# MLP up projection in 512-column matmuls: high weights times both activation halves

**Profile.** How to read it: one execution, slowest core, us unless ns; L and a number is a source line. 1 busy time by engine, 2 the same in 40 slices (tenths; PEclk the granted TensorE clock), 3 DMA queues, 4 the chain that set the end, 5 groups by cost and what they waited for, 6 DMA issues and landing times.

```text
span 2670.8 us, 42496 instructions
## 1 busy us (share of the span) xinstructions
PE 2564.0 (96%) x15535; PEld 2278.2 (85%) x15535; DVE 1752.2 (66%) x2205; ACT 1159.2 (43%) x1454; POOL 185.7 (7%) x212
## 2 busy tenths in 40 slices
PE   4999989999999999999899999998899999999999
PEld 4988878998988989988788888886688888888887
DVE  4565465777877876687666666675556656665676
ACT  3444444543443444454233333333445544554453
POOL 2100000000000000032111111110000000000000
PEclk9999999999999999999999999998999999999999
DMA  6754456787777877764565666652546565556655
GB/s 161 244 141 113 127 169 225 224 286 260 254 237 245 257 245 244 253 225 146 184 194 180 189 187 194 194 171 92 161 130 186 188 205 179 184 188 204 180 180 175
DMA packets 277833, 520.74 MB, mean 195 GB/s; under 512 B 30680, under 2 KB 100880, under 8 KB 277072
## 3 DMA queue, kind: packets, MB, share of 16 engines
q1 hardware_dynamic: 251616, 403.66, 47.5%
q0 software_dynamic: 25392, 115.14, 14.5%
q10 hardware_dynamic: 704, 0.29, 0.0%
HBM read 511.68 MB, written 10.49 MB: 196 GB/s over the span
## 4 chain that ended last, share of the span: by engine, by line
PE 86%; DVE 6%; DMA 3%; ACT 2%; issue 1%; ACTq 0%; POOL 0%; POOLq 0%; DVEq 0%; SPq 0%
PE ps L1725 30%; PE ps L1717 18%; PE ps L1744 12%; PE ps L1747 6%; PE ps L2146 5%; PE ps L2158 5%; PE ps L2151 3%; DMA raw<-in_w_in 2%; PE ps L2105 1%; DVE acc L1346 1%; DVE wlo L1072 1%; PE ps L2084 1%; PE ps L1979 1%; ACT whi L643 1%; PE ps L2113 1%
## 5 line engine op out<-in xcount | busy, mean ns | idle before, releaser
L1072 DVE TENSOR_TENSOR wlo<-raw,whi 128x1024 fp32r<-128x1024 f32 (+2 forms) x776 | 942.1, 1223 | 569.8 <-ACT whi L643 548.7
L643 ACT ACTIVATE whi<-raw 128x1024 fp32r<-128x1024 f32 (+2 forms) x776 | 803.0, 1040 | 953.9 <-PE ps L1725 408.9
L1725 PE MATMUL ps<-whi,act 128*128 128x512 f32 (+2 forms) x2608 | 794.5, 386 | 11.2 <-DVE wlo L1072 9.1
L1725 PEld LDWEIGHTS ps<-whi,act 128*128 128x128 f32 x2608 | 485.3, 190 | 103.4 <-issue 9.1
L1717 PE MATMUL ps<-act,whi 128*128 128x256 f32 (+2 forms) x2880 | 530.3, 286 | 14.9 <-DVE wlo L1072 14.3
L1725 PE MATMUL ps<-wlo,act 128*128 128x512 f32 (+2 forms) x1304 | 500.7, 384 | 0.0
L1717 PEld LDWEIGHTS ps<-act,whi 128*128 128x128 f32 (+1 forms) x2880 | 453.6, 192 | 17.4 <-issue 10.2
L1717 PE MATMUL ps<-act,wlo 128*128 128x256 f32 (+2 forms) x1440 | 410.5, 285 | 0.0
L1744 PE MATMUL ps<-act,whi 128*128 128x512 f32 x1376 | 379.3, 396 | 5.9 <-POOL act L548 4.6
L1725 PEld LDWEIGHTS ps<-wlo,act 128*128 128x128 f32 x1304 | 247.2, 190 | 45.6
L1346 DVE SCALAR_TENSOR_TENSOR arena<-arena,cond 128x768 f32<-128x768 f32 (+1 forms) x330 | 281.5, 876 | 5.5 <-DMA arena<-in_w_ada 2.6
(11 more groups left out here) (291 smaller groups left out, 2079.7 us busy)
## 6 DMA issues: line engine op xcount, KB each, us to landing
arena<-in_w_ada POOLq DMA_DIRECT2D x128, 768.0 KB, 5.9
raw<-in_ffn_w_up SPq DMA_DIRECT2D x160, 512.0 KB, 4.4
raw<-in_w_mlp_in SPq DMA_DIRECT2D x128, 512.0 KB, 5.1
raw<-in_w_mlp_out SPq DMA_DIRECT2D x128, 512.0 KB, 4.8
raw<-in_na_w_qkv SPq DMA_DIRECT2D x96, 512.0 KB, 4.8
raw<-in_ffn_w_down SPq DMA_DIRECT2D x84, 512.0 KB, 4.5
raw<-in_w_in SPq DMA_DIRECT2D x64, 384.0 KB, 3.6
raw<-in_w_in SPq DMA_DIRECT2D x32, 512.0 KB, 4.7
```

Source lines behind the costliest of these rows:

```text
L643: act.activation(a, b, ACT.Copy).then_inc(hi_done, 1)
L1072: dve.tensor_tensor(a, b, c, ALU.subtract).then_inc(lo_done, 1)
L1725: ins = pe.matmul(o, a, b, start=start and i == 0, stop=last and i == 2, skip_group_check=True)
```

**Timings so far.**

| what | value |
|---|---|
| median of 3 executions | 2670.44 us (2664.27 to 2672.84) |
| the profiled execution, its own time | 2672.45 us |
| its span in the profile | 2670.8 us |
| granted TensorE clock, mean of the span | 0.981 |
| TensorE busy | 2564.0 us, 96% |
| VectorE busy | 1752.2 us, 66% |
| ScalarE busy | 1159.2 us, 43% |
| VectorE busy in an MLP up stretch, 662 to 752 us | 71.04 of 90.00 us |
| VectorE busy in an MLP down stretch, 574 to 660 us | 72.04 of 86.00 us |
| TensorE busy in the same two stretches | 90.00 of 90.00 and 86.00 of 86.00 us |

**Task.**

```python
def squared_relu_mlp(h, w1, w2):
    return jnp.square(jax.nn.relu(h @ w1)) @ w2          # w1 2048 x 8192, w2 8192 x 2048
...
    for l in range(DEPTH):                               # DEPTH is 1
        h = rmsnorm(x, norm_mix[l])
        x = x + token_mixing(h, w_in[l], ...)
        h = rmsnorm(x, norm_mlp[l])
        x = x + squared_relu_mlp(h, w_mlp_in[l], w_mlp_out[l])
    return rmsnorm(x, norm_final)
```

**Modification.** In the up projection `unit_columns` (per weight tile three matmuls of 256 columns: high by high, high by low, low by high, all into one 256-column sum) gives way to `unit_merged`, which the FFN of the second block uses already. It runs one matmul of 512 columns with the high weights, for the high and the low activations side by side, and one of 256 columns with the low weights. The two halves of the 512 columns have to be added afterwards: ScalarE copies the second half out of PSUM, VectorE adds the first half to it, and relu reads that sum from SBUF. A tile `Z[q]` takes four PSUM banks instead of two, so the accumulators of the down projection, the banks of the adaptive-norm sums and some scratch banks move, and the first up tile has to wait until the last panel of the output projection has been added to `x`; that addition is moved ahead of three weight splits on VectorE.

```diff
 # TensorE, mlp_turn
+                        if i == 0 and not first:
+                            pe.wait_ge(ada_col, g * 2 + (q - 1))
+                        if i == 0 and q == 0 and first:
+                            pe.wait_ge(drained[1], D_OUT[1])
                         for j in range(8):
...
-                            unit_columns(g * 64 + (i * 16 + U_MLP), 8 * q + j, q, 4, 2 * j, 0)
+                            unit_merged(g * 64 + (i * 16 + U_MLP), 8 * q + j, q, 4, 2 * j)
...
-                            unit_rows(g * 64 + (i * 16 + U_MLP + 32), 8 * q + j, q, 2 * j, S)
+                            unit_rows(g * 64 + (i * 16 + U_MLP + 32), 8 * q + j, q, 2 * j, S, acc=GD)
 # ScalarE, mlp_up
                     for j in range(4, 20):
+                        q = j // 8 - 1
+                        if j % 8 == 3:
+                            act.wait_ge(unit_used, g * 64 + i * 16 + (U_MLP + 8 * q + 8))
+                            act.activation(up_z..., Z[q][:, :, S:2 * S], ACT.Copy).then_inc(mlp_half_ok, 1)
                         split(g * 64 + i * 16 + U_MLP, j)
                         if j % 8 == 3:
-                            q = j // 8 - 1
-                            act.wait_ge(unit_used, g * 64 + i * 16 + (U_MLP + 8 * q + 8))
-                            act.activation(relu, Gf[q], ACT.Relu).then_inc(drained[q], 1)
                             act.wait_ge(drained[q], g * 4 + i + (D_OUT[q] + 1))
+                            own.done(act.activation(relu, up_z, ACT.Relu))
                             act.wait_ge(hid_v, g * 4 + i * 2 + (q + AHEAD))
                             own.done(act.activation(sqr, relu, ACT.Square))
 # VectorE: new function, called in mlp_half before the split of the same step
+            def up_sum(g, i, q):
+                dve.wait_ge(mlp_half_ok, g * 4 + (2 * i + q + 1))
+                z = up_z.rearrange("p (c t) -> p c t", t=S)
+                dve.tensor_tensor(z, z, Z[q][:, :, 0:S], ALU.add).then_inc(drained[q], 1)
...
+                        if up and j % 8 == 3:
+                            up_sum(g, i, j // 8 - 1)
                         if not end:
                             split(u0, j)
 # VectorE, output projection: the last panel is added after the split j == 8 instead of j == 11
-                    if n and j == 9:
+                    if n and j == 9 - n // 3:
                         turn(2, 0, g_mlp, at_=range(2 * n - 2, 2 * n))
-                dve.wait_ge(x_again, 64)
-                add_panel(n, n % 2, U_OUT + 8 * n + 8, drained[n % 2])
+                    if j == (8 if n == 3 else 11):
+                        dve.wait_ge(x_again, 64)
+                        add_panel(n, n % 2, U_OUT + 8 * n + 8, drained[n % 2])
 # banks: ada_sums go to bank 3 (up) and bank 7 (down) instead of bank 4; scratch and transposed tiles of the
 # last turn go to banks 2, 3 and 6
```

More of the change, by code:

```diff
@@ L202, in program @@
         Z = [ps[:, 4 * q:4 * q + 4, :] for q in range(2)]
+        ADA_AT = [ps[:, 3, :], ps[:, 7, :]]
         GD = [ps[:, 4 * q:4 * q + 2, :] for q in range(2)]
@@ L245, in program @@
         ctxr = area(13056, RT, D)
-        relu = area(0, 1024)
+        relu, up_z = area(0, 1024), area(3072, 1024)
         sqr = area(1024, 1024)
@@ L348, in program @@
         x_done, stored = sem("x_done"), sem("stored")
-        z_half = sem("z_half")
+        z_half, mlp_half_ok = sem("z_half"), sem("mlp_half_ok")
         f_a, f_v, f_h = sem("f_a"), sem("f_v"), sem("f_h")
@@ L831, in mlp_up @@
             def mlp_up(g):
-                with own.loop(0, 2, 2) as i:
+                with own.loop(0, 2, 4) as i:
                     for j in range(4, 20):
+                        q = j // 8 - 1
+                        if j % 8 == 3:
+                            act.wait_ge(unit_used, g * 64 + i * 16 + (U_MLP + 8 * q + 8))
+                            act.activation(up_z.rearrange("p (c t) -> p c t", t=S), Z[q][:, :, S:2 * S], ACT.Copy)\
+                                .then_inc(mlp_half_ok, 1)
                         split(g * 64 + i * 16 + U_MLP, j)
                         if j % 8 == 3:
-                            q = j // 8 - 1
-                            act.wait_ge(unit_used, g * 64 + i * 16 + (U_MLP + 8 * q + 8))
-                            act.activation(relu, Gf[q], ACT.Relu).then_inc(drained[q], 1)
                             act.wait_ge(drained[q], g * 4 + i + (D_OUT[q] + 1))
+                            own.done(act.activation(relu, up_z, ACT.Relu))
                             act.wait_ge(hid_v, g * 4 + i * 2 + (q + AHEAD))
@@ L843, in mlp_up @@
                                            sqr.rearrange("p (c t) -> p c t", t=S), ACT.Copy).then_inc(hid_a, 1)
-            with own.loop(0, 3, 4) as g:
+            with own.loop(0, 3, 8) as g:
                 mlp_up(g)
@@ L863, in _ @@
             mlp_up(3)
-            junk_a = X[3]
+            junk_a = X[2]
             def final_squares(n):
@@ L884, in turn_step @@
                     k = 2 * at + c
-                    z = X[1 + at % 2 if e == 3 else at % 4][:, c * S:c * S + S]
+                    z = (ps[:, 2 + at % 2, :] if e == 3 else X[at % 4])[:, c * S:c * S + S]
                     if e == 3:
@@ L1330, in add_scaled @@
                     v = x[:, r, 512 * n:512 * n + 512]
-                    ins = dve.scalar_tensor_tensor(out=v, in0=G[q][:, r, :], scalar=rms2[:, r:r + 1], in1=v,
+                    ins = dve.scalar_tensor_tensor(out=v, in0=GD[q][:, r, :], scalar=rms2[:, r:r + 1], in1=v,
                                                    op0=ALU.mult, op1=ALU.add)
@@ L1385, in mlp_half @@
                                 if last and i + q == 2:
-                                    ada_out_wide(s, cx)
+                                    ada_out_wide(s, cx, 0 if up else 1)
                                 add_scaled(i * 2 + q, q, u0 + (8 * q + 8), drained[q], last and i + q == 2)
@@ L1392, in mlp_half, with ada_out_wide @@
                 if not last:
-                    ada_out_wide(s, cx)
-            def ada_out_wide(s, cx):
+                    ada_out_wide(s, cx, 0 if up else 1)
+            def ada_out_wide(s, cx, s_at):
                 dve.wait_ge(ada_mm, s + 1)
                 if cx:
-                    own.mark(dve.tensor_copy(modc[:, bass.ds(s * 6, 6)], X[0][:, 8:14]))
-                dve.tensor_copy(mods[:, bass.ds(s * 6, 6)], X[0][:, 0:6]).then_inc(ada_col, 1)
+                    own.mark(dve.tensor_copy(modc[:, bass.ds(s * 6, 6)], ADA_AT[s_at][:, 8:14]))
+                dve.tensor_copy(mods[:, bass.ds(s * 6, 6)], ADA_AT[s_at][:, 0:6]).then_inc(ada_col, 1)
             def final_product(n):
@@ L1451, in _ @@
                     own.done(ins)
-            own.done(dve.tensor_tensor_reduce(X[2], xs[:, 1, cs3], xs[:, 1, cs3], 1.0, 0.0, ALU.mult, ALU.add, fsq[:, 3, 3:4]))
+            own.done(dve.tensor_tensor_reduce(ps[:, 3, :], xs[:, 1, cs3], xs[:, 1, cs3], 1.0, 0.0, ALU.mult, ALU.add, fsq[:, 3, 3:4]))
             dve.wait_ge(fsq_ok, 1)
@@ L1993, in ctx_step @@
                         k = 2 * at + c
-                        o = X[1 + at % 2][:, c * S + P * r:c * S + P * r + P]
+                        o = ps[:, 2 + at % 2, c * S + P * r:c * S + P * r + P]
                         ins = pe.transpose(o, ctxr[:, r, P * k:P * k + P], ident)
@@ L2001, in mlp_turn @@
                         pe.wait_ge(drained[q], g * 4 + (i + D_OUT[q]))
+                        if i == 0 and not first:
+                            pe.wait_ge(ada_col, g * 2 + (q - 1))
+                        if i == 0 and q == 0 and first:
+                            pe.wait_ge(drained[1], D_OUT[1])
                         for j in range(8):
                             if i == 1 and q == 1 and j == 7:
-                                ada_sums(accL, X[0], (ada_done, g * 16 + 8), 6, cx)
+                                ada_sums(accL, ADA_AT[0], (ada_done, g * 16 + 8), 6, cx)
                             if first and i == 0 and q == 0:
                                 pe.wait_ge(a_lo, TURN_AT[2] + 2 * j + 2)
-                            unit_columns(g * 64 + (i * 16 + U_MLP), 8 * q + j, q, 4, 2 * j, 0)
+                            unit_merged(g * 64 + (i * 16 + U_MLP), 8 * q + j, q, 4, 2 * j)
                             if first and i == 0 and q == 0 and j == 0:
@@ L2018, in mlp_turn @@
                             if i == 1 and q == 1 and j == 7:
-                                ada_sums(accL, X[0], (ada_done, g * 16 + 16), 6, cx)
-                            unit_rows(g * 64 + (i * 16 + U_MLP + 32), 8 * q + j, q, 2 * j, S)
+                                ada_sums(accL, ADA_AT[1], (ada_done, g * 16 + 16), 6, cx)
+                            unit_rows(g * 64 + (i * 16 + U_MLP + 32), 8 * q + j, q, 2 * j, S, acc=GD)
                             if last and i == 0 and j % 2 == 1:
```

**Predicted.** TensorE was taken to bound the kernel in the MLP, busy 90.00 of 90.00 us in an up stretch. The sum was 2670.4 - 9.3 + 0.8, about 2662 us, range 2653 to 2671.

**After the run.** The edit hardly moved the run time (-0.36%).

The changed kernel takes 2660.78 us (median of 20 executions, 2654.68 to 2668.07), the kernel before 2670.66 us (20 executions, 2664.27 to 2674.69). The ratio is 0.9964, with a 95% interval of 0.9957 to 0.9972: 7.5 to 11.5 us of 2670.66 us are gone. The profiled execution of the changed kernel took 2662.9 us, its span is 2661.2 us.

A forecast was written before the change was run, and what follows sets the result against it.

The forecast's parts named there:

- 9.3 us from the pace of the second block's FFN: MLP up projection: a unit of 8 weight tiles takes 2.80 us instead of 2.88; over 128 units 9 to 10 us saved.
- The start: First up tile waits about 1.4 us for the last panel's addition, the 0.73 us wait goes; net loss about 0.8 us.
- I expect no wait of TensorE from it: At 16 halves, a ScalarE copy of 1.03 us and VectorE addition of 1.22 us lie beside TensorE without delaying it.
- VectorE's load: In an up stretch of 88 us, VectorE goes from 71 to about 76 busy us, no more than the down stretch bears.
- The strong way to a slower time: Drains hold splits back past the ring's slack: 16 x 2.25 = 36 us added, about 2698 us; slower had chance 0.09.

**Why the prediction was right, but for one step.**

**The main cause of the 9.9 us is that TensorE runs two matmuls per weight tile in the MLP's up projection where it ran three.** The forecast was 9.3 us from the pace of the second block's FFN, which already ran the merged form (its own 128 units at 0.08 us each make 10.2 us). In the MLP the pace became the same 0.350 us a tile, from 0.36 us, and at a full clock the last up stretch went from 93.6 to 91.1 us; four such stretches make 10 us. With the 512-column matmul alone cut in two again, that stretch took 93.5 us and the kernel 2674.25 us, beside 2671.34 us for the kernel before on the same chip. So the merged matmul is shown as the cause, and the forecast size was 0.7 us short.

Where the saving sits is seen at the granted clock's two levels. The columns that pass are the same in both forms, 768 a tile. At a granted clock of one half (0.50 in both places) three 256-column matmuls took 0.64 us in the kernel before:

```profile
68.12 0.63 PE L1717 MATMUL ps<-act,whi 128*128 128x256 f32 x2
68.55 0.41 PE L1717 MATMUL ps<-act,wlo 128*128 128x256 f32 x1
68.76 0.63 PE L1717 MATMUL ps<-act,whi 128*128 128x256 f32 x2
```

Four merged tiles in the changed kernel took 2.56 us, again 0.64 us each:

```profile
750.50 1.91 PE L1757 MATMUL ps<-act,whi 128*128 128x512 f32 x4
752.20 1.05 PE L1760 MATMUL ps<-act,wlo 128*128 128x256 f32 x4
753.06 0.96 PE L1738 MATMUL ps<-whi,act 128*128 128x512 f32 x2
```

There the merge gains nothing. At the full clock half of 0.64 us would be 0.32 us, but the three matmuls took 0.36 us and the merged two 0.350 us. The excess over the columns is 13 ns a matmul in the old form and 15 ns in the merged one, which has one matmul less: 40 ns a tile became 30. The Trainium skill, "TensorE: Matmul & The Clock Gate", section "Wait — 56ns, not 53.3ns?", describes such a cost for back-to-back matmuls: none at the low clock, about 2.5 ns per matmul at the high one. The trace agrees with the first. On the second it differs: at 2.5 ns the 1024 matmuls saved would be worth 2.6 us, an estimate by that page, and 10 us were measured.

Each of these matmuls loads weights of its own, so the merge also saves 1024 weight loads (15535 became 14511 in the whole kernel). In the last up stretch before the change the loads were busy 93.59 of 93.60 us, after it 79.79 of 91.10 us. Loads that fill the time are still an unlikely bound: matmuls of one column, each with a load of its own, start every 0.105 us (twelve in 1.26 us), and three of these are 0.315 us, less than the 0.36 us of a tile. The 512-column matmuls of the down projection show the same excess of 13 ns (0.68 us for three, 1.28 us at the half clock). Whether the start or the load holds the excess wasn't separated.

**The start was priced right.** The first merged tile needs four PSUM banks, two of which the last panel of the output projection still held. 0.8 us were forecast; the wait of 1.43 us for that panel's addition, in place of one of 0.73 us a little later, makes 0.7 us.

**The step that failed is "I expect no wait of TensorE from it", said of the added copy and addition.** In the drains themselves it held: with copy and addition left out, the up stretch took 91.1 us, the same as with them. VectorE's load stayed under the forecast, which had it go from 71 to 76 us of a stretch: a whole up stretch went from 72.4 to 75.4 us busy (of 95.6 and 94.5 us), as three of its four additions fall into it and the fourth into the next one. What was overlooked is the work that stands behind the last drain in VectorE's program: the scaling of the context rows, for which TensorE was already waiting 1.50 us before the change. That wait became 2.89 us. In the profile the matmuls behind it ran at the half clock for some 5 us, and the last down stretch, 93.9 us before, took 98.2 us. With the scaling moved ahead of the last up half it took 92.4 us, with no wait and at the full clock; with copy and addition left out the wait was 1.47 us again. An average load of VectorE tells nothing of such a place; the list of TensorE's waits before the change had named it, with 1.5 us and VectorE as its cause:

```profile
PE ps L1995 <- DVE arena L1440: 1.5, 1, 1.5
```

A second wait was in no term of the forecast either: at the start of the third turn TensorE waits 1.40 us where it waited 0.65 us. It is there without the copy and the addition, too (1.13 us), and its cause stays open.

The sum of the parts, 10 saved and 0.7, 1.4 and 0.75 lost, is 7.2 us. In the two profiles the MLP is some 6.5 us shorter without the time that the falls of the clock cost. 9.9 us were measured, 7.5 to 11.5 by the interval. The mean granted clock was 0.9813 in the 20 executions of the changed kernel and 0.9804 in 17 of the kernel before; 0.0009 of 2661 us is 2.4 us, about what is missing. Whether the change or chance raised the clock isn't shown. The forecast of 2662 us stands 1.2 us from the 2660.78 us measured, and that close a hit is in part luck: the 2.1 us of waits that it left out were made up by a saving 0.7 us larger than its term and by the clock.

The strong way to a slower time, that the drains would hold back the weight splits for 36 us, did not come about: the last up stretch took 91.1 us with the drains' copy and addition and without them.

**What to carry to other kernels.**

Where TensorE is busy without a gap and several matmuls use the same weights, putting their moving operands side by side in one 512-column matmul saves a matmul, here 10 ns of 360, if PSUM has the room; the price can be read from any stage of the same kernel that already does it. Work added beside the bound engine is free only as far as nothing else stands behind it in program order: go through the list of waits of the bound engine first, since a wait that exists already can grow by what is put ahead of its cause, here from 1.50 to 2.89 us. What is shown for a stretch is best compared between stretches with a granted clock of 1.00 in both profiles.

**What the runs showed of the hardware that was not expected.**

The excess over the columns, 13 to 15 ns a matmul at the full clock, is nothing at the half clock (0.64 us a tile in both forms), so this merge gained only at the full one.

A short wait of TensorE may cost twice. In both profiles with a wait of 2.9 us at the context's transposes (the changed kernel, and the one with the matmul cut in two) the matmuls right behind it ran at half pace; in both with a wait of 1.5 us (the kernel before, and the one without copy and addition) and in the one with no wait they did not. In the changed kernel that added some 2.9 us to the 2.9 us of the wait, in the one with the matmul cut in two some 1.7 us. With one profile of each kernel this is an observation, not a rule, and the clock also falls with no wait: in the changed kernel it was 0.62 from 654.0 to 658.5 us and 0.61 from 1026.0 to 1030.4 us, with TensorE busy throughout, both times just behind 24 one-column matmuls of the adaptive-norm sums; behind the same 24 from 837.75 to 840.35 us it did not fall.
